# The Gated DeltaNet scan unrolled as a pipeline over ten passes, and the router's loads moved into the RWKV scan

### What is the reference?

```python
decay = jnp.exp(jnp.where(incl, G[..., :, None] - G[..., None, :], -jnp.inf))
M = jnp.where(strict, jnp.einsum('nbhik,nbhjk->nbhij', kb, kc) * decay, 0.0)
A = M + jnp.eye(CHUNK, dtype=f32)
u = solve(vc * bc[..., None])               # triangular solves with A
w = solve(kb * jnp.exp(G)[..., None])
qk = jnp.einsum('nbhik,nbhjk->nbhij', qc, kc) * decay
def step(S, inp):
    q_n, k_n, u_n, w_n, qk_n, gl_n = inp
    v_new = u_n - jnp.einsum('bhck,bhkv->bhcv', w_n, S)
    o = jnp.einsum('bhck,bhkv->bhcv', q_n, S) + jnp.einsum('bhij,bhjv->bhiv', qk_n, v_new)
    S = S * gl_n[..., None, None] + jnp.einsum('bhck,bhcv->bhkv', k_n, v_new)
    return S, o
```

### What does the change do?

The GDN loop becomes slots written out one by one. In slot `it` TensorE runs the inverse of pass `it` in half-width levels, and between the levels the end of pass `it - 1` (w, c, y, t) and the beginning of pass `it + 1` (grow, scores). VectorE transposes the half-width blocks in place of the second product of a level. The `keep_clock` products go, the copies that gathered a pass's heads on GpSimd go, buffers are doubled, and the sample's initial state has its own buffer and is loaded ahead. The half-width masks lie in the constant table. The four loads of router weights and biases go out within the RWKV scan, and before the first tile's mix only four constants are waited for. The diff, cut:

```diff
+            sp.wait_ge(*s_tm.pe.at(f"t{3 * NT - 1}"))
+            for d in range(2):
+                sp.dma_start(g_sb[1][:, d], A["state_gdn"][0, 0, d].rearrange("h k v -> k h v")).then_inc(state_in, 16)
...
             sp.wait_ge(rstate_out, 16)
+            sp.dma_start(rw_[:, :, 0:GROUPS], A["router_group_w"][0].rearrange("(k p) n -> p k n", p=P)).then_inc(router_in, 16)
+            sp.dma_start(rw_[:, :, GROUPS:], A["router_expert_w"][0].rearrange("(k p) n -> p k n", p=P)).then_inc(router_in, 16)
+            sp.dma_start(rtb[:, 0:GROUPS], A["router_group_b"][0].partition_broadcast(P)).then_inc(router_in, 16)
+            sp.dma_start(rtb[:, GROUPS:], A["router_expert_b"][0].partition_broadcast(P)).then_inc(router_in, 16)
...
+            sp.dma_start(bias_row[:, :], A["norm2_g"][0].partition_broadcast(P)).then_inc(norm2_in, 16)
             sp.dma_start(wout, A["w_out"][0].rearrange("(k p) n -> p k n", p=P)).then_inc(wout_in, 16)
             sp.dma_start(x[:, 0, :], A["x_prompt"][0]).then_inc(x_again, 16)
             sp.dma_start(x[:, 1:, :], A["x_sample"][0].rearrange("(t p) d -> p t d", p=P)).then_inc(x_again, 16)
-            sp.dma_start(rw_[:, :, 0:GROUPS], A["router_group_w"][0].rearrange("(k p) n -> p k n", p=P)).then_inc(cst_in, 16)
-            sp.dma_start(rw_[:, :, GROUPS:], A["router_expert_w"][0].rearrange("(k p) n -> p k n", p=P)).then_inc(cst_in, 16)
-            sp.dma_start(rtb[:, 0:GROUPS], A["router_group_b"][0].partition_broadcast(P)).then_inc(cst_in, 16)
-            sp.dma_start(rtb[:, GROUPS:], A["router_expert_b"][0].partition_broadcast(P)).then_inc(cst_in, 16)
-            sp.dma_start(bias_row[:, :], A["norm2_g"][0].partition_broadcast(P)).then_inc(cst_in, 16)
...
-                for s_ in range(4):
-                    m = nc.tensor.transpose(ps[4][:, P * s_:P * (s_ + 1)], g_vf[:, s_, :], ident)
-                m.then_inc(*S.tick("vtm"))
-                keep_clock(5, 10)
...
-                inverse_pe(pe, S, s_gdn, it, lambda s_: g_lt[:, s_, :])
...
-                m.then_inc(*S.tick("t2"))
-                keep_clock(6, 4)
...
+            def level_y(it, k):
+                par = it % 2
+                pe.wait_ge(*T.dve.at(f"x{k - 1}_{it}"))
                 for s_ in range(4):
+                    for h in range(2):
+                        i = nc.tensor.matmul(ps[0][RD * h:RD * (h + 1), RD * s_:RD * (s_ + 1)], lower[par][:, s_, RD * h:RD * (h + 1)], r_x[par][:, s_, :], start=True, stop=True)
+                i.then_inc(*S.tick(f"y{k}_{it}"))
+            def level_x(it, k):
+                par = it % 2
+                pe.wait_ge(*T.act.at(f"y{k}_{it}"))
+                pe.wait_ge(*T.dve.at(f"xt{k - 1}_{it}"))
                 for s_ in range(4):
+                    for h in range(2):
+                        i = nc.tensor.matmul(ps[1][RD * h:RD * (h + 1), RD * s_:RD * (s_ + 1)], r_xt[par][:, s_, :], r_y[:, s_, RD * h:RD * (h + 1)], start=True, stop=True)
+                i.then_inc(*S.tick(f"x{k}_{it}"))
...
+            def w_gpe(it, d):
+                if d == 0:
+                    pe.wait_ge(*T.act.at(f"rhs{it}"))
+                    pe.wait_ge(*T.act.at(f"xf{it}"))
+                    if it + 1 < G_ITS:
+                        pe.wait_ge(*T.dve.at(f"qk{it + 1}"))
+                elif it:
+                    pe.wait_ge(*T.dve.at(f"yout{it - 1}"))
+                for hh in range(2):
+                    i = nc.tensor.matmul(ps[2 + d][:, 256 * hh:256 * (hh + 1)], r_xf[:, 2 * d + hh, :], g_rhs[:, 2 * d + hh, :], start=True, stop=True)
+                i.then_inc(*S.tick(f"w{it}" if d else f"w0_{it}"))
...
+            def c_gpe(it, d):
+                pe.wait_ge(*T.act.at(f"ws{it}{d}"))
+                pe.wait_ge(*T.act.at(f"kd{it}{d}"))
+                for hh in range(2):
+                    s_ = 2 * d + hh
+                    nc.tensor.matmul(ps[5 + d][:, 256 * hh:256 * hh + P], g_w[:, s_, 0:P], g_qk[it % 3][:, s_, :], start=True, stop=True)
+                    i = nc.tensor.matmul(ps[5 + d][:, 256 * hh + P:256 * (hh + 1)], g_w[:, s_, 0:P], g_kd[it % 2][:, s_, :], start=True, stop=True)
+                i.then_inc(*S.tick(f"c{it}{d}"))
...
+            def slot_gpe(it):
+                inv, tail, head = 0 <= it < G_ITS, 0 <= it - 1 < G_ITS, 0 <= it + 1 < G_ITS
+                if inv:
+                    pe.wait_ge(*T.pool.at(f"clear{it}"))
+                    level_y(it, 1)
+                if tail:
+                    w_gpe(it - 1, 0)
+                if inv:
+                    level_x(it, 1)
+                if tail:
+                    w_gpe(it - 1, 1)
+                if inv:
+                    level_y(it, 2)
+                if head:
+                    grow_gpe(it + 1)
+                if inv:
+                    level_x(it, 2)
+                if tail:
+                    c_gpe(it - 1, 0)
+                if inv:
+                    level_y(it, 3)
+                if tail:
+                    c_gpe(it - 1, 1)
+                if inv:
+                    level_x(it, 3)
+                if head:
+                    scores_gpe(it + 1, 0)
+                if inv:
+                    level_y(it, 4)
+                if head:
+                    scores_gpe(it + 1, 1)
+                if inv:
+                    level_x(it, 4)
+                    kv_gpe(it)
+                    level_y(it, 5)
+                if tail:
+                    y_gpe(it - 1, 0)
+                if inv:
+                    level_x(it, 5)
+                    level_xt(it, 5)
+                if tail:
+                    y_gpe(it - 1, 1)
+                if inv:
+                    last_y(it)
+                if tail:
+                    t_gpe(it - 1)
+                if inv:
+                    last_xt(it)
+            pe.wait_ge(*s_prep.act.at("negeg"))
+            pe.wait_ge(*s_l2.dve.at("out", 7))
+            for it in range(-1, G_ITS + 1):
+                slot_gpe(it)
...
+            def slot_gact(it):
+                inv, tail, head = 0 <= it < G_ITS, 0 <= it - 1 < G_ITS, 0 <= it + 1 < G_ITS
+                if inv:
+                    copy_y(it, 1)
+                if tail:
+                    weigh(it - 1, 0)
+                    decayed_k(it - 1, 0)
+                if inv:
+                    copy_y(it, 2)
+                if tail:
+                    weigh(it - 1, 1)
+                    decayed_k(it - 1, 1)
+                if inv:
+                    copy_y(it, 3)
+                if head:
+                    decays(it + 1)
+                if inv:
+                    copy_y(it, 4)
+                    copy_y(it, 5)
+                if head:
+                    off_blocks(it + 1)
+                if inv:
+                    rhs_k(it)
+                    copy_last_y(it)
+                    whole_inverse(it)
+                    rhs_v(it)
+            act.wait_ge(gzero, 1)
+            act.wait_ge(*s_prep.dve.at("gs"))
+            for it in range(-1, G_ITS + 1):
+                slot_gact(it)
...
+            def slot_gdve(it):
+                inv, tail, head = 0 <= it < G_ITS, 0 <= it - 1 < G_ITS, 0 <= it + 1 < G_ITS
+                if inv:
+                    level_x(it, 1)
+                    level_xt(it, 1)
+                if 0 <= it - 2 < G_ITS:
+                    state_gdve(it - 2)
+                if inv:
+                    level_x(it, 2)
+                    level_xt(it, 2)
+                if head:
+                    dif_gdve(it + 1)
+                if inv:
+                    level_x(it, 3)
+                    level_xt(it, 3)
+                if tail:
+                    maps_gdve(it - 1)
+                if inv:
+                    level_x(it, 4)
+                    level_xt(it, 4)
+                if head:
+                    lower_gdve(it + 1)
+                if inv:
+                    level_x(it, 5)
+                    level_xt(it, 5)
+                if head:
+                    start_dve(it + 1)
+                    qk_gdve(it + 1)
+                if tail:
+                    out_gdve(it - 1)
+            for it in range(-1, G_ITS + 2):
+                slot_gdve(it)
...
-            dve.wait_ge(cst_in, 16 * 9)
-            dve.wait_ge(x_again, 32)
+            dve.wait_ge(cst_in, 16 * 4)
             dve.wait_ge(*s_route.act.at("silz"))
-            for c in range(2):
-                nc.vector.scalar_tensor_tensor(modk[:, c, 2, :], modk[:, c, 2, :], 1.0, bias_row[:, :], ALU.add, ALU.mult).then_inc(*s_route.dve.tick("gain2"))
-            dve.wait_ge(*s_route.dve.so_far())
...
             mix_dve(0)
+            dve.wait_ge(norm2_in, 16)
+            dve.wait_ge(x_again, 32)
+            for c in range(2):
+                nc.vector.scalar_tensor_tensor(modk[:, c, 2, :], modk[:, c, 2, :], 1.0, bias_row[:, :], ALU.add, ALU.mult).then_inc(*s_route.dve.tick("gain2"))
+            dve.wait_ge(*s_route.dve.so_far())
+            dve.wait_ge(router_in, 16 * 4)
             tail_dve(0, 0)
```

(190 more changed lines are left out.)

395 lines of the change are left out of this document (120 added, 275 removed).

### Where does the old version spend its time?

How to read it: one execution, slowest core, us unless ns; L and a number is a source line. 1 busy time by engine, 2 the same in 40 slices (tenths; PEclk the granted TensorE clock), 3 DMA queues, 4 the chain that set the end, 5 groups by cost and what they waited for, 6 DMA issues and landing times. The chain is left out here.

```text
span 2190.6 us, 36197 instructions
## 1 busy us (share of the span) xinstructions
PE 1660.5 (76%) x13628; PEld 1141.7 (52%) x13628; DVE 767.6 (35%) x1790; ACT 542.9 (25%) x1306; POOL 252.4 (12%) x481
## 2 busy tenths in 40 slices
PE   4999999889999858889994576527777777777740
PEld 3555664778888747777773334314444434334420
DVE  2000421445555546767772655301111111111114
ACT  2000236422323345555551112101000000000110
POOL 1000000311212142323220000010000000000001
PEclk9999989999999979999997687659889899888875
DMA  9343053000000000000003000089999999999952
GB/s 351 116 151 118 21 198 129 1 20 0 0 0 0 21 2 3 2 7 3 2 18 139 10 10 20 10 233 384 380 385 385 385 384 385 384 382 385 384 208 96
DMA packets 168736, 334.58 MB, mean 153 GB/s; under 512 B 24570, under 2 KB 41338, under 8 KB 168509
## 3 DMA queue, kind: packets, MB, share of 16 engines
q1 hardware_dynamic: 154656, 308.58, 39.0%
q0 software_dynamic: 4720, 14.95, 2.3%
q10 hardware_dynamic: 9264, 9.72, 1.4%
HBM read 303.85 MB, written 29.38 MB: 152 GB/s over the span
## 5 line engine op out<-in xcount | busy, mean ns | idle before, releaser
L1051 PE MATMUL ps<-ring,vz 128*64 128x256 f32 x1216 | 165.7, 440 | 52.7 <-DMA ring<-in_expert_up 50.3
L590 PE MATMUL ps<-hT,ring 128*128 128x320 f32 x704 | 197.8, 441 | 8.3 <-ACT hT L1253 5.5
L1051 PE MATMUL ps<-fm,vz 128*64 128x256 f32 x1152 | 157.1, 441 | 53.0 <-DMA fm<-in_expert_up 51.9
L590 PEld LDWEIGHTS ps<-hT,ring 128*128 128x128 f32 x704 | 135.7, 194 | 76.9 <-issue 19.5
L1051 PEld LDWEIGHTS ps<-ring,vz 128*64 128x64 f32 x1216 | 101.2, 160 | 111.2 <-issue 70.1
L1569 ACT ACT_TABLE_LOAD x37 | 47.5, 1283 | 433.6 <-DVE vz L2082 382.9
L2085 DVE TENSOR_TENSOR vz<-vz,ps 128x256 f32<-128x256 f32 x37 | 15.6, 421 | 394.0 <-PE ps L1051 394.0
L1051 PEld LDWEIGHTS ps<-fm,vz 128*64 128x64 f32 x1152 | 95.8, 160 | 108.7 <-issue 74.5
L1388 ACT COPY ring<-ps 64x256 f32<-64x256 f32 x200 | 73.3, 366 | 121.5 <-PE ps L793 119.0
L333 PE MATMUL ps<-ring 128*128 128x128 f32 x480 | 80.2, 290 | 9.2 <-DVE ring L378 8.8
L643 PE MATMUL ps<-ring,hT 128*128 128x512 f32 (+1 forms) x240 | 85.7, 512 | 0.8 <-PE ps L590 0.5
(11 more groups left out here) (379 smaller groups left out, 2817.6 us busy)
## 6 DMA issues: line engine op xcount, KB each, us to landing
ring<-in_expert_gate SPq DMA_DIRECT2D x19, 2048.0 KB, 19.9
ring<-in_expert_up SPq DMA_DIRECT2D x19, 2048.0 KB, 24.0
hT<-in_expert_down SPq DMA_DIRECT2D x19, 2048.0 KB, 21.6
fm<-in_expert_gate SPq DMA_DIRECT2D x18, 2048.0 KB, 20.2
fm<-in_expert_up SPq DMA_DIRECT2D x18, 2048.0 KB, 23.9
fm<-in_expert_down SPq DMA_DIRECT2D x18, 2048.0 KB, 21.5
x<-in_ada_w SPq DMA_DIRECT2D x8, 2048.0 KB, 11.0
ring<-in_w_in SPq DMA_DIRECT2D x7, 2048.0 KB, 9.1
```

The costliest lines, as they stand in the source:

```text
L590: m = nc.tensor.matmul(ps[2 * (job % 2) + g][:, 0:HALF], ring[:, u, k, P * ct:P * (ct + 1)], hT[:, k, HALF * g:HALF * (g + 1)], start=k == ...
L1051: m = nc.tensor.matmul(ps[bank][BT * h:BT * (h + 1), 0:256], e_xT[u][:, k, :], w_[:, k, 256 * h:256 * (h + 1)], start=k == 0, stop=k == KD ...
```

### What were the times without the change?

| what | before |
|---|---|
| median of 3 runs (lowest to highest) | 2186.66 us (2185.87 to 2190.09) |
| profiled execution, its span | 2192.51 us, 2190.6 us |
| busy share of the span: TensorE, VectorE, ScalarE, GpSimd | 76%, 35%, 25%, 12% |

### What did the forecast say?

The prediction took TensorE to bound the GDN scan; 130 us from the scan and 17 us from the tail sum to 147 us off 2186.7, about 2039 us. It predicted 2038 us, range 2016 to 2062.

### What happened to the run time?

New time over old: 0.9282, so faster.

The kernel after takes 2031.79 us (median of 4 runs, 2029.79 to 2033.02) against 2186.82 us: a ratio of 0.9282, 95% interval 0.9267 to 0.9296 (the two medians alone give 0.9291), so 155 us less. The span of its profiled execution is 2029.8 us against 2190.6 us, 160.8 us less; the profiled execution of before, 2192.51 us, lay 5.7 us above its median, which is nearly all of the difference between the two numbers.

What follows compares the result with a forecast made beforehand.

Steps and rivals of the forecast that it cites:

- the tail was to give 17 us: Tail: first mix runs in VectorE's 23.83 us idle time, but output weights and x still load, so 17 us, not 24.
- The scan's term: GDN scan: ten slots of about 22 us in place of passes of 36.9 us, ending 130 us earlier.
- The busy share: GDN slot: TensorE's share as in the RWKV scan, busy 65.78 of 72 us, with a little less overlap in the count.
- The step that was not enough: GDN scan before: TensorE bounds it, being busy for 32.66 us of a 36 us middle stretch at full clock.
- The forecast's division of 21 us by a busy share: GDN slot: 21 us of TensorE work, with the RWKV scan's busy share, makes a slot of about 22 us.
- the rival: GDN scan: without keep_clock the clock falls, ten slots take 420 us, kernel near 2225 us; slower by over 0.2%: 0.03.

### Why was the prediction right, and which of its reasons was not enough?

**The main cause.** The scan became 138.8 us shorter because work of the neighbour passes stands on TensorE in the waits of the inverse. With the same half-width products, passes in strict order, the kernel took 2191.55 us, as long as before (ratio 1.0003), at 38.7 us a pass; in the pipeline a pass is 20.9 us. Of these 17.8 us some 4.3 us are the clock, which fell to 0.69 in the mean when nothing filled the waits, and about 13.5 us are the waits themselves: with idle products in them the clock was 1.00, the pass 34.4 us, and the kernel took 2146.48 us. All changes inside a pass together (half-width levels, unrolled code, no gathering copies) are worth the 2.5 us between 36.9 and 34.4 us as long as the passes stand in order.

That does not make the half width a small part of the 16.0 us a pass. In the pipeline TensorE is busy for 20.0 of 20.9 us, so its work is what is left, and a pass of before has about 30.0 us of real products. A pipeline of full-width levels could not have come below some 30 us a pass, an estimate from these two rows; it was not tried. Then the overlap alone would have won at most about 7 us, the half width alone 2.5 us, and both together 16.0 us. Passes in the four arrangements:

| arrangement | a pass, us | TensorE busy, us | clock |
|---|---|---|---|
| before: full-width levels, loop, 14 idle products | 36.9 | 33.4 | 1.00 |
| half-width levels, passes in order | 38.7 | 26.4 | 0.69 |
| the same, with idle products in the waits | 34.4 | 32.8, idle products included | 1.00 |
| after: half-width levels, pipeline | 20.9 | 20.0 | 1.00 |

**The total.** The forecast was 2038 us, 147 us less than before; measured were 2031.79 us, 155 us less. The scan was to give 130 us and gave 138.8; the tail was to give 17 us and gave 17.4. The scan's term was sized a little low: the slot was put at 22 us and is 20.9. TensorE's work was counted at 21 us from whole records, and is 20.0 us: most level groups hold TensorE for 0.61 or 0.62 us until the next work starts, and not for their record's 0.69, and the eight transposes of k and v took 1.03 us where 2.0 were put, while w, scores, c and y came to 2.1 or 2.2 us each and not 2.0. The busy share was taken as a little more than the RWKV scan's 91%, and is 96%.

**The step that was not enough: that TensorE bounds the scan before because it is busy for 32.66 of 36 us, so that a pass shrinks with its work.** In that busy time stood fourteen idle products a pass, about 3.45 us. They were no slack: without them TensorE was busy for 31.25 of 38.3 us at a clock of 0.96, and the kernel became 13 us slower. And cutting the real products from about 30.0 to 20.0 us a pass while the order stayed serial brought 2.5 us at full clock. The serial half-width pass is a chain through three engines in which TensorE takes turns with ScalarE and VectorE. Before, a level worked on its two directions in turn, so that products of one stood in the copies of the other, as these lines show; a half-width level takes both directions in one group and has no such partner. That this is why the smaller work won so little in order is read from the traces, and no run parts it.

```profile
741.40 0.63 PE L333 MATMUL ps<-ring 128*128 128x128 f32 x4
742.07 0.37 ACT L356 COPY ring<-ps 128x256 f32<-128x256 f32 x1 [1.88 <-PE ps L333]
742.21 0.71 PE L333 MATMUL ps<-ring 128*128 128x128 f32 x4 [0.18 <-DVE ring L378]
```

The forecast's division of 21 us by a busy share came out because the change also filled the chain's waits with other passes' work; the share was taken from the RWKV scan, built in that way already. In the pipeline the reading does hold: with every y and x group issued twice TensorE was busy for 4.6 us more (24.65 of a slot of 24.97 us) and the slot was 4.07 us longer.

**The way in which it might have become slower**, the clock at its lower level throughout the scan, did not come about with the overlap: the middle slot's clock is 1.00 without any idle product. Without the overlap it happens in part: 0.50 in the levels, which is the lower level, 0.69 in the mean of a pass, and ten passes of 38.7 us. So the rival named the right danger and the change carried its own remedy. Its time was added up a little high: 51 us more in the scan and 17 us less in the tail are 2221 us and not 2225. The Trainium skill says in TensorE: Matmul & The Clock Gate, Part 1, of the two levels that "the default state is throttled, and activity releases the throttle"; the passes at 0.69 and at 1.00, which differ in idle products only, agree.

**The tail.** The idle time ahead of the first mix was to shrink by less than its 23.83 us because the output weights and x still have to be loaded. That held: 9.19 us are left and end with the load of x. With the router's loads, the norm gain and the first mix's wait put back as before and the scan left as after, the kernel took 2052.78 us, 18 us more by the ratios. Most of that is the order of the waits and not the place of the loads. The wait for x and the norm gain ends 21.5 us after the RWKV scan (1059.42 us) in place of 23.8 us, which is 2.3 us; x itself landed at 1198.6 us before, 19.7 us after the scan. The other 15 us are the first mix: before, it stood between the norm gain's product, done at 1205.11 us, and the second mix at 1220.53 us; now it runs while x is on its way, and the second mix starts at 1061.82 us, right behind the product's end. So the forecast's 17 us were right in size and in what fills the wait, but with the router's loads left where they were, the new order of the waits alone would have won most of it, an estimate from these rows; it was not run.

**What followed kept its time.** The stretch from the end of the GDN scan to the end of the RWKV scan changed by 2.2 us and all behind the first output projection by 2.4 us, so nothing was given back in the experts' loads, although they began 160 us earlier.

### What carries over to other kernels?

A high busy share of an engine is a bound only if its work is real and it waits for nobody: take out the filler, look at what ends each gap, and ask whether a chain through several engines sets the time. In such a chain less work alone can win little: ten us fewer of products brought 2.5 us a pass in serial order. Overlap fills the waits, and then the number of products is what is left; here the two together brought 16.0 us a pass. Behind a wait for loads, let only that work stand which needs them: the first mix ahead of the wait is some 15 of the tail's 17 us, and the router's loads in an idle queue about 2.

### What did the runs show of the hardware that was not expected?

The issue of the load of the expert router's weights took 1.72 us within the RWKV scan, where the queue was otherwise idle, and 9.73 us (before) or 11.02 us (put back) behind the output weights and x. So most of that time was not the load's own.

A change between half-width groups and full-width products seems to cost TensorE time. When each level group was issued twice, the second set of eight products added 0.46 us, but a single group between other products holds TensorE for 0.61 us (508.10 to 508.71 us in the serial passes with idle products); four 128-column products between groups hold it for 1.09 us (507.01 to 508.10 us), while in a row of their own kind, four take 0.90 us (520.50 to 521.40 us in the same trace). That is about 0.34 us for there and back; a slot has eleven stretches of half-width groups between other products, so nearly 4 us of its 20.9 us may go that way, an estimate from these differences. The page TensorEngine Tiling (Array Packing) of the Trainium skill has, under Key Properties, that "Changing tiling mode (not just tile) drains the TensorE"; the differences agree with it, though no run here isolates it.
